# Who computes the low parts of the pooling layer's mixed blocks: VectorE alone, or GpSimd for six of the eight

## The chip, the cores and the metric

One core of a Trainium2 chip runs the kernel. The metric is device time in microseconds (us), the median of several executions. The engines are TensorE (PE in the profile; PEld are its weight loads), VectorE (DVE), ScalarE (ACT), GpSimd (POOL) and SyncE (SP), which issues most of the DMAs. Each engine works through its own queue of instructions in order; semaphores tie the queues together, and an instruction that waits holds up everything behind it in its queue.

## The reference, cut to what matters

The model is a four-layer decoder trunk. Layer 0 and layer 3 are gated linear attention (GLA), layer 1 is sparse attention, and layer 2 is a multi-scale pooling mixer, where the change lies. Each layer is normed on the way in and added to the residual on the way out. There are 512 prompt tokens and 32 sample tokens, 544 in all, and a model width of 1024.

```python
def pool_mixer(h, prefix, start_pos, w_in, w_grp, scale, w_out):
    u, g = _split(h @ w_in, [POOL_WIDTH, POOL_WIDTH])
    ...
    d = jnp.stack(diffs, axis=2).astype(u.dtype)
    y = jnp.einsum('blgc,gcd->blgd', d, w_grp).reshape(B, L, POOL_WIDTH) * scale
    return (y * jax.nn.silu(g)) @ w_out, ext[:, -P:]
```

`diffs` are trailing means over 2, 4, 8 and 16 tokens, less the token itself: one window for each of four groups of 256 channels. A group is mixed by its own 256x256 matrix, scaled, gated by `silu(g)` and then projected by `w_out`.

## The kernel before, in words

**Products in three parts.** A product of two float32 matrices is made from halves: each operand is kept as a high part (rounded to fp32r, a rounded float32 form) and a low part (the operand less its high part), and TensorE makes three matmuls for each pair of 128-row blocks: high by high, high by low, low by high (`product`, lines 794 to 796). Activations lie transposed, 8 blocks of 128 channels by 544 tokens; the token axis is cut in two `PARTS` of 272.

**Weights.** The list `weights` gives the order in which weight blocks are read. SyncE loads each into one of three buffers (`raw`, line 575) as soon as the one before in that buffer has been split; ScalarE makes its high part (`split_hi`, through the helper `copy`, line 1542); GpSimd makes its low part in four pieces of 128x512 (line 758), in the order of the list. For the pooling layer that order is four blocks of `u`, four of the gate `g`, the group matrices `grp`, and four blocks of `out` (256 output channels each, numbered 0 to 3 here).

**The pooling layer's end, where the change is.** In `pooling` of TensorE, after the gate products, the group matrices make the eight mixed blocks `y` (two for each group; two half products of six matmuls for each block, 96 matmuls). The sixteen half products go round eight PSUM banks, so that one takes the bank of the one eight before it, once that has been read. Then `out_proj` makes 16 half blocks of 24 matmuls; the first two blocks (m = 0 and 1, from output weights 0) ask for the low part of mixed block k before their k-th group of three matmuls, by `ready` (line 935).

VectorE, in its own `pooling`, runs a loop over the eight mixed blocks k:
- it waits until the low part of block k-2 has been made (line 2754), because the float32 product lies in one of only two buffers `d_tmp` (they are the tensors `ss_mean` and `ss_y`, and the profile shows them under these names);
- for each part it multiplies the PSUM result by the scale and by the gate into `d_tmp[k % 2]` (line 2757);
- it then makes the low part of block k-1 (line 2763), and in the last round that of block 7 too: `d_tmp` less the high part, 128x544, into `lo`, which the profile names `h_lo`.

ScalarE, between the product and the low part, rounds `d_tmp` to the high part `h_hi` and signals `y_hi` for block k. After the eight roundings it loads another table of functions, makes the high part of output weights 1, and goes on to the input of layer 3. GpSimd has no part in the mixed blocks: in this stretch it splits `grp`, then output weights 0, then output weights 1, each when ScalarE's high part is there. In the two GLA layers GpSimd already makes three of the low parts of the branch (`branch_lo`, line 738).

Of the kernel before, what the change touches and what calls it, by code (L numbers as in the profile page):

```python
# [14 lines left out]
F32 = mybir.dt.float32  # L15
# [3 lines left out]
ALU = mybir.AluOpType  # L19
# [5 lines left out]
KT = D // P  # L25
# [33 lines left out]
KINDS = (0, 1, 2, 0)  # L59
# [24 lines left out]


POOL_PIECES = (0, 1, 3)


class Plan:
# [7 lines left out]
def program(nc, plan, x_prompt, x_sample, state_gla, cache_k, cache_v, cache_idx_k, state_pool, page_table,  # L97
# [5 lines left out]
    with ExitStack() as ctx:  # L103
# [8 lines left out]
        def sig(name, *key, also=(), n=1):  # L112

            s = semaphore(name)
            count[name] = count.get(name, 0) + n
            for k in (key, ("all",)) + tuple(also):
                plan.value[(name,) + k] = count[name]
            return s, n

        def on(name, *key):  # L120

            return semaphore(name), plan.value[(name,) + key] if planned else 1
# [511 lines left out]
        def _(pool):  # L634
# [97 lines left out]
            def branch_lo(L, i):  # L732
# [5 lines left out]
                pool.tensor_tensor(lo[:, k, cols(t)], GLA[L][7][:, i % 4].rearrange("p (k t) -> p k t", k=4),  # L738
                                   hi[:, k, cols(t)].bitcast(F32), ALU.subtract).then_inc(*sig("h_lo_pool", L, t, half))

            for n, key in enumerate(weights):
                if KINDS[key[0]] == 0 and key[1:] == ("out", 1):
                    for i in POOL_PIECES:
                        branch_lo(key[0], i)
                if key[1:] == ("v", 1, 0) and KINDS[key[0]] == 0:
                    gate_weights(key[0])
                if n == 2:
                    other_constants()
                if key == (dsa_at, "q", 3):
                    sample_queries(dsa_at, 0, 0)  # L750
                if key == (dsa_at, "v", 1):
                    sample_queries(dsa_at, 0, 1)
                if key == (dsa_at, "v", 2):
                    sample_queries(dsa_at, 1, 0)
                    sample_queries(dsa_at, 1, 1)
                for x, k in enumerate(pieces(key)):
                    pool.wait_ge(*on("split_hi", key, x * 2 // len(pieces(key)) if n else ("k", x)))
                    pool.tensor_tensor(pair_view(w_lo, key)[:, k], raw_view(key)[:, k],  # L758
                                       pair_view(w_hi, key)[:, k].bitcast(F32), ALU.subtract)\
                        .then_inc(*sig("split", key, x, also=((key,),) if k.stop == items[index[key]][2] else ()))  # L760
                for x in gates_after(key):
                    for k in (2 * x, 2 * x + 1):
                        pool.wait_ge(*on("gate_raw", (key[0], "g", k), 1))
                        pool.tensor_tensor(gate_d[:, k, :], gate_d[:, k, :], rstd[:], ALU.mult)\
                            .then_inc(*sig("gate_mul", key[0], k))

        @block.tensor
        def _(pe):
# [161 lines left out]
            def out_proj(L, between=None):  # L930
                last = L == len(KINDS) - 1

                def ready(k, part):
                    if KINDS[L] == 2:
                        pe.wait_ge(*on("h_lo", L, "y", k))
                    elif KINDS[L] == 0 and part == 0 and k % 4 == 0:
                        pe.wait_ge(*on("h_lo_pool", L, *OUT_PIECES[(1, 3)[k // 4]]))
                        pe.wait_ge(*on("h_lo", (L, "out"), 2, k // 4))
                    elif k == 0 and KINDS[L] == 0:
                        pe.wait_ge(*on("h_lo", (L, "out"), SMP, 1))  # L940
                    elif k == 0:
                        pe.wait_ge(*on("h_lo", (L, "out"), *(QUADS[-2] if part == 0 else (SMP, 1))))
# [1162 lines left out]
        def _(dve):  # L2105
# [596 lines left out]
            def pooling(L):  # L2702
                dve.wait_ge(*on("stores_v", "all"))
                dve.memset(u_p[:, :, 0:PADW], 0.0).then_inc(*sig("u_pad", L))
                dve.wait_ge(*on("u_pad", L))
                link(dve.reciprocal(inv_cnt[:], inv_cnt[:]))
                norm(L)
                hi, lo = H[L % 2]
                dve.wait_ge(*on("pool_small"))
                dve.wait_ge(*on("u_old", L, 1))  # L2710
                for k in range(KT):
                    grp = k // 2
                    w = WINDOWS[grp]
                    tmp = d_tmp[k % 2]
                    if k == 0:
                        f_scaled((L, "u", 0), u_p[:, 0, PADW:], "u", u_new[:, 0, :])
                    if k + 1 < KT:
                        f_scaled((L, "u", k + 1), u_p[:, k + 1, PADW:], "u", u_new[:, k + 1, :])
                    dve.wait_ge(*on("u_placed", L, k))
                    src, src_s = u_p[:, k, :], u_s[:, k]  # L2720

                    for i in range(grp + 1):
                        s = 1 << i
                        dst, dst_s = win[:, i % 2, :], win_s[:, i % 2]
                        dve.tensor_tensor(dst[:, 2 * s - 1:], src[:, 2 * s - 1:], src[:, s - 1:PADW + SEQ - s],
                                          ALU.add).then_inc(*sig("vec_chain", count.get("vec_chain", 0)))
                        link(dve.tensor_tensor(dst_s[:, :, 2 * s:], src_s[:, :, 2 * s:],
                                               src_s[:, :, s:PADW + DQ - s], ALU.add))
                        src, src_s = dst, dst_s
                    if k >= 2:  # L2730
                        dve.wait_ge(*on("d_lo", L, k - 2))
                    dve.scalar_tensor_tensor(out=tmp[:, 0:SEQ], in0=src[:, PADW:], scalar=1.0 / w,
                                             in1=u_p[:, k, PADW:], op0=ALU.mult, op1=ALU.subtract)\
                        .then_inc(*sig("vec_chain", count.get("vec_chain", 0)))
                    dve.tensor_tensor(small_d[:, 0:w - 1], src[:, PADW:PADW + w - 1], inv_cnt[:, 0:w - 1], ALU.mult)\
                        .then_inc(*sig("vec_chain", count.get("vec_chain", 0)))
                    link(dve.scalar_tensor_tensor(out=tmp[:, SEQ:TOK].rearrange("p (b q) -> p b q", b=DB),
                                                  in0=src_s[:, :, PADW:], scalar=1.0 / w, in1=u_s[:, k, :, PADW:],
                                                  op0=ALU.mult, op1=ALU.subtract))

                    dve.tensor_tensor(tmp[:, 0:w - 1], small_d[:, 0:w - 1], u_p[:, k, PADW:PADW + w - 1],
                                      ALU.subtract).then_inc(*sig("d_tmp", L, k))
                    for done in ([k - 1] if k else []) + ([k] if k == KT - 1 else []):
                        dve.wait_ge(*on("d_hi", L, done))
                        dve.tensor_tensor(d_lo[:, done, :], d_tmp[done % 2][:], d_hi[:, done, :].bitcast(F32),
                                          ALU.subtract).then_inc(*sig("d_lo", L, done))
                for k in range(KT):
                    f_scaled((L, "g", k), gate_p[:, k, :], "gate_dve")
                dve.wait_ge(*on("d_lo", L, KT - 1))
                for k in range(KT):  # L2750
                    name = (L, "y", k)
                    dve.wait_ge(*on("gate", L, k))
                    if k >= 2:
                        dve.wait_ge(*on("h_lo", L, "y", k - 2))
                    for part, c in PARTS:
                        dve.wait_ge(*on("proj", name, part))
                        dve.scalar_tensor_tensor(out=d_tmp[k % 2][:, c],
                                                 in0=psum[:, bank_of("proj", name, part), 0:HC],
                                                 scalar=scale_p[:, k:k + 1], in1=gate_p[:, k, c], op0=ALU.mult,
                                                 op1=ALU.mult).then_inc(*sig("y_read", name, part))  # L2760
                    for done in ([k - 1] if k else []) + ([k] if k == KT - 1 else []):
                        dve.wait_ge(*on("y_hi", L, done))
                        dve.tensor_tensor(lo[:, done, :], d_tmp[done % 2][:], hi[:, done, :].bitcast(F32),
                                          ALU.subtract)\
                            .then_inc(*sig("h_lo", L, "y", done,
                                           also=[((L, "out"), t, 1) for t in range(TILES)] if done == KT - 1 else ()))
                resid(L)
# [49 lines left out]
```

## Time and profile before

| what | value |
|---|---|
| median of three runs | 1134.51 us (1131.99 to 1134.9) |
| the profiled execution's own time | 1133.51 us |
| its span in the profile | 1131.8 us |
| busy: TensorE, its weight loads | 97%, 84% |
| busy: VectorE, ScalarE, GpSimd | 59%, 43%, 34% |

The span counts from the first to the last instruction of the profiled execution; the execution's own time is 1.7 us longer. Times such as 824.37 are microseconds from the span's start. A timeline's row may stand for several instructions of one kind that follow each other: the second column is then the time from the first's start to the last's end. Successive matmuls overlap in their last part, so their pace is read from start to start. In square brackets a row says how long the engine had been idle, and what released it.

### The profile page before, as it was taken

Reading aid. Unit: us, or ns where it says so; the run is one execution under the profiler, and the core shown is the slowest. Engines: PE = TensorE matmul, PEld = TensorE weight load, DVE = VectorE, ACT = ScalarE, POOL = GpSimd, SP = SyncE. Lnnn points to the kernel's source line nnn. Section 1 sums busy time; section 2 is a strip of 40 time slices with the busy share of each in tenths; the row PEclk is TensorE's granted clock in tenths of the full one; section 3 lists DMA queues with packets and bytes.
Section 4 is the critical chain, followed back from the end, with each engine's and each line's share of the span. In section 5 each row is a group of like instructions: output and inputs, shape, how many; then the busy total and the mean of one; then the engine's idle time right before and its main releaser. Section 6 shows DMA issues by size and latency. Waiting matters only on the chain. (4 is left out here: it accounts for less than half of the span.)

```text
span 1131.8 us, 25807 instructions
## 1 busy us (share of the span) xinstructions
PE 1096.7 (97%) x10675; PEld 956.1 (84%) x10675; DVE 671.4 (59%) x1235; ACT 489.8 (43%) x959; POOL 388.1 (34%) x327
## 2 busy tenths in 40 slices
PE   8999999899999999999999999999999999999897
PEld 6889887899758987889955599999999889988796
DVE  6462355755999679777454645596455272255642
ACT  6542377642434222222364554332444352367643
POOL 5545132343313423114300045354334245312330
PEclk9999999999999999999999999999999999999999
DMA  5335235142315776883779962232230334344202
GB/s 171 108 113 167 94 112 188 61 124 70 118 41 187 242 256 215 271 290 114 261 300 409 373 205 77 74 112 84 95 113 3 112 106 149 103 131 131 85 28 79
DMA packets 126698, 168.97 MB, mean 149 GB/s; under 512 B 19288, under 2 KB 92288, under 8 KB 126575
## 3 DMA queue, kind: packets, MB, share of 16 engines
q1 hardware_dynamic: 114569, 152.75, 40.5%
q10 hardware_dynamic: 12014, 14.59, 3.9%
q8 instruction: 84, 1.38, 0.5%
q14 instruction: 31, 0.25, 0.1%
HBM read 150.86 MB, written 16.81 MB: 148 GB/s over the span
## 5 line engine op out<-in xcount | busy, mean ns | idle before, releaser
L758 POOL TENSOR_TENSOR w_lo<-raw,w_hi 128x512 fp32r<-128x512 f32 x265 | 357.1, 1380 | 639.5 <-ACT w_hi L1542 639.4
L794 PE MATMUL psum<-h_hi,w_hi 128*128 128x272 f32 x1584 | 462.0, 292 | 7.2 <-DVE h_lo L2476 5.5
L796 PE MATMUL psum<-h_hi,w_lo 128*128 128x272 f32 x1584 | 457.7, 289 | 0.0
L795 PE MATMUL psum<-h_lo,w_hi 128*128 128x272 f32 x1584 | 455.8, 288 | 0.0
L794 PEld LDWEIGHTS psum<-h_hi,w_hi 128*128 128x128 f32 x1584 | 297.3, 188 | 20.7 <-issue 18.7
L795 PEld LDWEIGHTS psum<-h_lo,w_hi 128*128 128x128 f32 x1584 | 297.6, 188 | 0.1
L796 PEld LDWEIGHTS psum<-h_hi,w_lo 128*128 128x128 f32 x1584 | 296.9, 187 | 0.0
L1542 ACT ACTIVATE w_hi<-raw 128x1024 fp32r<-128x1024 f32 (+1 forms) x135 | 133.3, 1033 | 111.8 <-PE psum L796 77.1
L794 PE MATMUL psum<-w_hi,h_hi 128*128 128x512 f32 (+2 forms) x352 | 124.6, 354 | 0.9 <-issue 0.8
L795 PE MATMUL psum<-w_lo,h_hi 128*128 128x512 f32 (+2 forms) x352 | 121.2, 344 | 0.0
L796 PE MATMUL psum<-w_hi,h_lo 128*128 128x512 f32 (+2 forms) x352 | 121.1, 344 | 0.0
L2587 DVE STREAM_TRANSPOSE smp_keys<-smp_keys 128x2048 f32<-128x2048 f32 x32 | 72.7, 2296 | 32.5 <-DMA smp_keys<-in_cache_k_dram 32.1
L2251 DVE TENSOR_TENSOR XT<-psum,XT 128x272 f32<-128x272 f32 x64 | 28.0, 441 | 87.7 <-PE psum L796 87.7
L794 PEld LDWEIGHTS psum<-w_hi,h_hi 128*128 128x128 f32 (+1 forms) x352 | 64.0, 182 | 14.9 <-issue 4.8
L796 PEld LDWEIGHTS psum<-w_hi,h_lo 128*128 128x128 f32 (+1 forms) x352 | 64.1, 182 | 9.1
L795 PEld LDWEIGHTS psum<-w_lo,h_hi 128*128 128x128 f32 (+1 forms) x352 | 64.2, 182 | 8.6 <-issue 0.8
L1542 ACT ACTIVATE h_hi<-XT,gains 128x272 fp32r<-128x272 f32 x48 | 25.1, 523 | 75.0 <-DVE XT L2251 75.0
L1355 PE MATMUL psum<-smp_keys,raw 32*32 32x256 f32 x2048 | 45.4, 385 | 3.7 <-DVE smp_keys L2587 1.9
L2171 DVE TENSOR_TENSOR sq_sum<-sq_sum,sq_new 128x272 f32<-128x272 f32 x54 | 42.3, 784 | 1.5 <-ACT sq_new L1615 1.5
L1355 PEld LDWEIGHTS psum<-smp_keys,raw 32*32 32x32 f32 x2048 | 29.2, 103 | 14.7 <-issue 5.1
L1542 ACT ACTIVATE gla_s_now<-gla_s_now,gla_fac 128x256 f32<-128x256 f32 x64 | 27.3, 497 | 30.6 <-DVE gla_s_now L2356 21.8
L2576 DVE MAX8 dsa_top<-dsa_score_s 32x8 f32<-32x1056 f32 x32 | 39.6, 1238 | 0.8
(332 smaller groups left out, 1368.1 us busy)
## 6 DMA issues: line engine op xcount, KB each, us to landing
smp_keys<-in_cache_k_dram SPq DMA_DIRECT2D x128, 256.0 KB, 4.4
raw<-in_gla_w_in_dram SPq DMA_DIRECT2D x23, 1024.0 KB, 5.9
raw<-in_dsa_w_in_dram SPq DMA_DIRECT2D x17, 1024.0 KB, 5.5
spare<-in_cache_v_dram SPq DMA_DIRECT2D x34, 512.0 KB, 8.1
raw<-in_cache_v_dram SPq DMA_DIRECT2D x30, 512.0 KB, 8.3
gla_s_in<-in_state_gla_dram SPq DMA_DIRECT2D x16, 512.0 KB, 7.3
raw<-in_gla_w_out_dram SPq DMA_DIRECT2D x8, 1024.0 KB, 6.4
out_dram<-gla_s_in ACTq DMA_DIRECT2D x16, 512.0 KB, 3.6
```

The costliest lines, as they stand in the source:

```text
L758: pool.tensor_tensor(pair_view(w_lo, key)[:, k], raw_view(key)[:, k], pair_view(w_hi, key)[:, k].bitcast(F32), ALU.subtract)\
L794: pe.matmul(out, lh, rh, start=start, stop=False)
L795: pe.matmul(out, lh, rl, start=False, stop=False)
L796: return pe.matmul(out, ll, rh, start=False, stop=stop)
L1355: mm = pe.matmul(psum[band(c), 2 + i, 0:2 * P], q_bands[band(i), j, c, bl, :], keys[band(i), :, c, j, :], start=first and j == 0, stop=Fal ...
L1542: return act.activation(out, in_, ACT.Copy, scale=scale)
L2171: dve.tensor_tensor(sq_sum[:, c], sq_sum[:, c], sq_new[:, blocks(L).index((m, part)) % 2, :], ALU.add)\
L2251: dve.tensor_tensor(XT[:, m, c], psum[:, bank_of("proj", name, part), 0:HC], XT[:, m, c], ALU.add)\
L2576: link(dve.max(out=top8[0:m, :], in_=scores))
L2587: dve.transpose(held(s), held(s)).then_inc(*sig("kt_s", L, u))
```

## The change

The low parts of mixed blocks 0 to 5 are made by GpSimd and signalled by a semaphore of their own (`h_lo_pool`); those of blocks 6 and 7 stay on VectorE. In GpSimd's queue the six stand just ahead of the split of output weights 1. TensorE's `ready` and VectorE's wait for block k-2 ask for the semaphore of the engine that makes the block's low part. Buffers, ScalarE's work and all DMAs are as before.

```diff
+MIXED = 6
...
+            def mixed_lo(L, k):
+
+                hi, lo = H[L % 2]
+                pool.wait_ge(*on("y_hi", L, k))
+                pool.tensor_tensor(lo[:, k, :], d_tmp[k % 2][:], hi[:, k, :].bitcast(F32), ALU.subtract)\
+                    .then_inc(*sig("h_lo_pool", L, "y", k))
+
             for n, key in enumerate(weights):
+                if KINDS[key[0]] == 2 and key[1:] == ("out", 1):
+                    for k in range(MIXED):
+                        mixed_lo(key[0], k)
...
                 def ready(k, part):
                     if KINDS[L] == 2:
-                        pe.wait_ge(*on("h_lo", L, "y", k))
+                        pe.wait_ge(*on("h_lo_pool" if k < MIXED else "h_lo", L, "y", k))
...
                     if k >= 2:
-                        dve.wait_ge(*on("h_lo", L, "y", k - 2))
+                        dve.wait_ge(*on("h_lo_pool" if k - 2 < MIXED else "h_lo", L, "y", k - 2))
...
-                    for done in ([k - 1] if k else []) + ([k] if k == KT - 1 else []):
+                    for done in ([k - 1] if k > MIXED else []) + ([k] if k == KT - 1 else []):
                         dve.wait_ge(*on("y_hi", L, done))
```

## Rows read from the trace of the kernel before

**Rows 1.** The page's first part: engine, busy us, share of the span, instructions.
```profile
PE 1096.7 (97%) x10675; PEld 956.1 (84%) x10675; DVE 671.4 (59%) x1235; ACT 489.8 (43%) x959; POOL 388.1 (34%) x327
```

**Rows 2.** Busy time by stretches; behind the engines TensorE's granted clock, DMA share, GB/s.
```profile
822.00:827.00 5.00, 3.80 (x28) 3.39 (x28) 4.14 (x8) 3.03 (x5) 0.00 (x0) 1.00 0.38 116
208.00:212.00 4.00, 2.38 (x19) 2.16 (x18) 2.98 (x5) 1.67 (x3) 3.06 (x3) 1.00 0.00 0
```

**Rows 3.** TensorE's waits from 826 us on: total us, times, longest.
```profile
PE psum L794 <- DVE h_lo L2476: 2.8, 2, 1.7
PE psum L794 <- DVE h_lo L2763: 1.1, 1, 1.1
```

**Rows 4.** TensorE's timeline, 805 to 835 us: start, us, engine, line, operation.
```profile
810.10 0.29 PE L794 MATMUL psum<-pool_d_hi,w_hi 128*128 128x272 f32 x1
...
822.18 0.29 PE L794 MATMUL psum<-h_hi,w_hi 128*128 128x272 f32 x1
...
824.37 0.29 PE L796 MATMUL psum<-h_hi,w_lo 128*128 128x272 f32 x1
825.74 0.36 PE L794 MATMUL psum<-h_hi,w_hi 128*128 128x272 f32 x1 [1.08 <-DVE h_lo L2763]
...
826.06 0.28 PE L796 MATMUL psum<-h_hi,w_lo 128*128 128x272 f32 x1
826.46 0.40 PE L794 MATMUL psum<-h_hi,w_hi 128*128 128x272 f32 x1
```

**Rows 5.** VectorE's timeline, 800 to 835 us.
```profile
813.32 0.50 DVE L2757 SCALAR_TENSOR_TENSOR ss_y<-psum,scale_p,pool_gate 128x272 f32<-128x272 f32 x1 [0.18 <-PE psum L796]
813.91 1.69 DVE L2763 TENSOR_TENSOR h_lo<-ss_mean,h_hi 128x544 fp32r<-128x544 f32 x1
815.69 0.91 DVE L2757 SCALAR_TENSOR_TENSOR ss_mean<-psum,scale_p,pool_gate 128x272 f32<-128x272 f32 x2
...
824.05 0.91 DVE L2757 SCALAR_TENSOR_TENSOR ss_y<-psum,scale_p,pool_gate 128x272 f32<-128x272 f32 x2
824.87 0.72 DVE L2763 TENSOR_TENSOR h_lo<-ss_mean,h_hi 128x544 fp32r<-128x544 f32 x1
825.68 0.73 DVE L2763 TENSOR_TENSOR h_lo<-ss_y,h_hi 128x544 fp32r<-128x544 f32 x1
```

**Rows 6.** ScalarE's timeline, 795 to 835 us.
```profile
816.63 0.66 ACT L1542 ACTIVATE h_hi<-ss_mean 128x544 fp32r<-128x544 f32 x1 [2.11 <-DVE ss_mean L2757]
...
824.99 0.66 ACT L1542 ACTIVATE h_hi<-ss_y 128x544 fp32r<-128x544 f32 x1 [0.97 <-DVE ss_y L2757]
...
826.96 2.01 ACT L1542 ACTIVATE w_hi<-raw 128x1024 fp32r<-128x1024 f32 x2
```

**Rows 7.** GpSimd's timeline, 795 to 840 us.
```profile
799.42 5.04 POOL L758 TENSOR_TENSOR w_lo<-raw,w_hi 128x512 fp32r<-128x512 f32 x4 [8.81 <-ACT w_hi L1542]
812.46 6.02 POOL L758 TENSOR_TENSOR w_lo<-raw,w_hi 128x512 fp32r<-128x512 f32 x4 [8.00 <-ACT w_hi L1542]
828.10 5.29 POOL L758 TENSOR_TENSOR w_lo<-raw,w_hi 128x512 fp32r<-128x512 f32 x4 [9.61 <-ACT w_hi L1542]
```

**Rows 8.** GpSimd's pieces, min/median/max ns: from 812.3, from 815; its groups by shape, line 764.
```profile
L758 POOL TENSOR_TENSOR w_lo<-raw,w_hi x2: 1303/1307/1311, 812.5 to 813.7; 128x512 fp32r<-128x512 f32 x2
...
L758 POOL TENSOR_TENSOR w_lo<-raw,w_hi x3: 1311/1772/1798, 813.7 to 816.7; 128x512 fp32r<-128x512 f32 x3
...
L764 POOL TENSOR_TENSOR dsa_gate<-dsa_gate,rstd 128x544 f32<-128x544 f32 x8 | 10.8, 1355 | 26.3 <-ACT dsa_gate L1542 26.3
```

**Rows 9.** Hand-overs: SyncE's, ScalarE's and GpSimd's timelines around 818, 1062 and 833 us.
```profile
818.51 0.37 SPq L575 DMA_DIRECT2D raw<-in_pool_w_out_dram  x1
...
1062.82 1.13 ACT L1542 ACTIVATE h_hi<-tmp_og 128x512 fp32r<-128x512 f32 x2
...
1064.03 1.28 POOL L738 TENSOR_TENSOR h_lo<-tmp_og,h_hi 128x512 fp32r<-128x512 f32 x1 [1.47 <-ACT h_hi L1542]
...
833.41 0.38 SPq L575 DMA_DIRECT2D raw<-in_gla_w_in_dram  x1
```

## The prediction

> **What bounds the kernel now.** I read the page's busy shares first, then TensorE by stretches, its waits, and the four engines' timelines around the place of the change. TensorE is busy 97% of the span [rows 1], so what counts is whether the change lengthens or shortens one of its gaps. The stage in question is the end of the pooling layer (layer 2). From 810.10 to 822.18 us TensorE makes the sixteen half products of the eight mixed blocks, 96 matmuls in 12.08 us, or 0.126 us each, without a gap; at 822.18 it begins the output projection, whose first half block needs the low part of mixed block k before its k-th group of three matmuls [rows 4]. In 822 to 827 it is busy 3.80 of 5.00 us [rows 2]. The matmul rows show two gaps there: 824.37 to 825.74 and 826.06 to 826.46, less a normal 0.126 each: 1.24 + 0.27 = 1.51 us [rows 4]. The list of waits names the releaser of the first one, the low parts of line 2763 (1.1 us) [rows 3]: block 6's low part comes when VectorE has ended the one that starts at 824.87, block 7's at 825.68 + 0.73 = 826.41 [rows 5], and TensorE starts block 7's group at 826.46. **So the time at which block 7's low part ends (826.41) fixes TensorE from there on.** Its waits after 826 us come to a few us in all, the largest being 2.8 on layer 3's own low parts [rows 3]: all of these are released by work that follows TensorE itself, so a shift at 826 is passed on to the end whole.
>
> **The cadence now.** Per block VectorE makes two products of line 2757 (0.91 us the pair) and one low part (0.71 to 0.73), about 1.63 us in all [rows 5]. ScalarE's rounding (0.66) stands between them [rows 6], and is covered because the low part is taken one block behind. Meanwhile GpSimd splits the weights of the first output block, line 758, from 812.46 to 818.48 in four pieces [rows 7], and then waits until 828.10.
>
> **Removed:** six low parts of line 2763 on VectorE, each some 0.72 us (the first took 1.69) [rows 5]. VectorE's own time there does not matter by itself; only what lies ahead of block 7's low part does.
>
> **Added, with its place:** six subtractions of 128x544 on GpSimd. They stand in its queue behind the split of output weights 0 and ahead of the split of output weights 1. GpSimd's row for the same operation and shape (line 764) is 1355 ns [rows 8]; I take 1.35. The nearest other rows are 1.30 for 128x512 (lower end) and 1.80, pieces that ran beside a VectorE low part (upper end) [rows 8].
>
> **The new wait.** There are two buffers for the products. VectorE's product of block k now waits for GpSimd's low part of block k-2. Queued behind that wait are all later products, and behind them ScalarE's rounding and again GpSimd. Before, the first low part ran at 813.91; now it can't start before GpSimd has done its split.
>
> First the split. Its first two pieces took 1.30 and 1.31 us, the last two about 1.8 [rows 8]; VectorE's first low part is the long one, 1.69 from 813.91, across the border of pieces two and three [rows 5]. So the two engines held each other up when both ran such a subtraction. The products of line 2757 at 813.32 (0.50) ran beside GpSimd with no loss to either [rows 5, 8]. In the changed kernel only such products stand beside the split, so I give it the time of an undisturbed one, 5.04 us as at 799.42 [rows 7]: it ends at 817.50, not 818.48. The Trainium skill, page "SBUF — State Buffer", section "Who interferes with whom", says that a VectorE instruction with two inputs in SBUF contends with a GpSimd instruction that reads SBUF; by that rule too the split gets its 0.98 us back, and the trace's two long pieces agree; a chain without that relief is the first rival below.
>
> Then the chain. Within a quartet the pieces follow at (5.04 - 1.30) / 3 = 1.25 us, 0.05 less than one lasts, so the first GpSimd low part runs 817.46 to 818.81 and the second to 820.11. One round (block k's low part to that of k+2) is: GpSimd to VectorE 0.07; the pair of products 0.91; VectorE to ScalarE 0.03 (815.69 + 0.91 = 816.60, then 816.63) [rows 5, 6]; rounding 0.66; ScalarE to GpSimd 0.08 (1062.82 + 1.13 = 1063.95, then 1064.03) [rows 9]; the low part 1.35. Sum: 3.10 us for two blocks, 1.55 for one, hardly below the 1.63 of now. The 0.07 is not shown as such: GpSimd to SyncE took 0.03 (812.46 + 6.02 = 818.48, then 818.51) [rows 7, 9], and VectorE to TensorE 0.15 (824.87 + 0.72 = 825.59, then 825.74) [rows 4, 5]; I take a value nearer to GpSimd's own row and keep both ends.
> - even blocks: 818.81, 821.91, 825.01;
> - odd blocks: 820.11, 823.21, 826.31.
> Block 7's product waits for block 5's low part: 826.38 to 827.29. Its rounding: 827.32 to 827.98. VectorE does block 6's low part meanwhile, ending at 827.95 or so; block 7's starts at about 828.06 and ends 0.73 later, at **828.79 instead of 826.41: 2.38 us later**. TensorE, which by then has stopped at blocks 4, 5, 6 and 7 (about 4 us instead of 1.5), goes on with 2.4 us of delay.
>
> **Other edits.** The bank reuse in the mixing costs nothing: TensorE's job for block 6 now needs block 2's products read by about 819.4 where it comes to it at 819.2; those few tenths lie ahead of a longer stop. The split of output weights 1 waits, as now, for ScalarE, which ends its last rounding, spends 1.31 us more and then makes the high part (826.96 now [rows 6]): it moves by the same 2.3 us as TensorE, and its first piece (now ready at 829.4) is wanted only after four half blocks of 24 matmuls, 12.1 us after 822.18 plus the gaps. If that cover were gone, one piece, 1.3 us, would be added. The SyncE queue gets the slot of output weights 0 one microsecond earlier, which nothing waits for, and layer 3's first weights (issued at 833.41 [rows 9]) 2.4 us later, as everything else.
>
> **Sum.** 1133.51 (profiled execution, 1.7 over its span) + 2.4 = 1135.9. The median of the runs lies 1.0 above that execution, so by it the result is 1136.9. I predict the middle, 1136.4. Bounds of the step: the chain holds four GpSimd low parts and three hand-overs, so 1.30 us each and 0.03 give 2.38 - 0.20 - 0.12 = 2.1; 1.80 us each, 0.15, and no relief of the split give 2.38 + 1.80 + 0.24 + 0.98 = 5.4.
>
> The Trainium skill's "GPSIMD Engine Reference", section "4.1 Engine selection", advises against this change: it calls GpSimd about twice as slow as VectorE for two-input elementwise work. By its 2, an estimate of 1.44 us for each from VectorE's 0.72, the sum would be 2.7 us; the rows here say 1.88.
>
> **Rivals.**
> - *Slower beyond doubt: GpSimd is held up by VectorE's products.* Place: the products of line 2757, which read the gate and the scale from SBUF. If each GpSimd low part took the 1.80 of the disturbed pieces and the split kept its 6.02, block 7's low part would come 2.38 + 4 x 0.45 + 0.98 = 5.2 us late: 1139.2. It decides from one microsecond over the forecast, +3.4. Against it: the pieces of 1.30 and 1.31 beside two such products [rows 8]. For it: the slow pieces overlap products too, at 815.69 [rows 5]. Chance 0.15.
> - *Faster: VectorE, relieved of 0.72 us a block, runs ahead and TensorE's stop goes.* That is worth at most the 1.51 us: 1133.0 by the median. It needs block 7's low part by 824.8 (822.18 + 7 x 0.377), 4.0 us before my 828.79, so the split would have to end at 813.5, after 1 of its 5 us. Nothing in the rows lets it. Chance 0.05.
> - *The delay is absorbed later.* 2.4 us would have to be regained in a TensorE wait after 826 that does not itself move; the waits there [rows 3] do. That gives 1134.5. Chance 0.08.
> - *The clock.* A longer stop could lower TensorE's clock. In 208 to 212 it was busy 2.38 of 4.00 us at a granted clock of 1.00 (2.4 GHz) [rows 2], about the share expected here. Chance 0.02, inside the first rival's range.
>
> **How the numbers follow.** The forecast has 0.70. About 0.3% (3.4 us) is what a measurement of this kernel can tell from no change, and the runs before spread by 2.9 us, so the forecast's +2.4 will mostly be read as no change: I give 0.60 of its 0.70 to that, 0.09 to slower and 0.01 to faster. The first rival and the clock give slower 0.14 and same 0.03. The other two give same 0.12 and faster 0.01. That makes faster 0.02, same 0.75, slower 0.23. The range goes from 1133.8, just under the low bound of the step on the quickest run shown (1132.0 + 2.1) and with the absorbed case in it, to 1139.2, the first rival.
>
> **What would show it.** Right: the split at 812 lasts about 5.0 us; six GpSimd rows of 1.35 follow it, the first two back to back, the others some 1.55 apart; each VectorE product pair from block 2 on is released by GpSimd; block 7's low part ends near 828.8; TensorE in 822 to 829.5 has some 4 us of gaps at the same clock. Wrong: if the six start before the split has ended, if their rounds are far from 3.1 us, or if TensorE's last group of block 7 starts before 827.5 or after 830.

## The result, and the profile after

The changed kernel takes 1137.97 us (median of 13 runs) against 1133.93 for the kernel before (13 runs): a ratio of 1.0035, 95% interval 1.0024 to 1.0045, so some 4.0 us more. That lies inside the predicted range (1133.8 to 1139.2) and 1.6 us above the predicted time. The profiled execution took 1138.20 us, its span is 1136.5. The busy times hardly moved [rows 1]: a few us from VectorE to GpSimd, and TensorE still at 97%.

```profile
PE 1098.3 (97%) x10675; PEld 957.1 (84%) x10675; DVE 666.9 (59%) x1229; ACT 490.0 (43%) x959; POOL 395.2 (35%) x333
```

Where the time went is seen in the timelines of the stage. In this execution the mixing begins 0.83 us later than in the one of before (VectorE's first product at 812.00, not 811.17); that lies ahead of the change and is the spread of executions, and I take it off in comparisons. Line numbers are 11 higher from the added lines on. GpSimd's timeline, beside [rows 7]:

```profile
813.29 5.02 POOL L769 TENSOR_TENSOR w_lo<-raw,w_hi 128x512 fp32r<-128x512 f32 x4 [8.00 <-ACT w_hi L1553]
818.28 1.36 POOL L746 TENSOR_TENSOR h_lo<-ss_mean,h_hi 128x544 fp32r<-128x544 f32 x1
819.59 1.35 POOL L746 TENSOR_TENSOR h_lo<-ss_y,h_hi 128x544 fp32r<-128x544 f32 x1
821.40 1.36 POOL L746 TENSOR_TENSOR h_lo<-ss_mean,h_hi 128x544 fp32r<-128x544 f32 x1 [0.46 <-ACT h_hi L1553]
...
825.85 1.34 POOL L746 TENSOR_TENSOR h_lo<-ss_y,h_hi 128x544 fp32r<-128x544 f32 x1
831.33 5.01 POOL L769 TENSOR_TENSOR w_lo<-raw,w_hi 128x512 fp32r<-128x512 f32 x4 [4.13 <-ACT w_hi L1553]
```

The split now lasts 5.02 us instead of 6.02, and the first low part follows it at once. VectorE's timeline, beside [rows 5]:

```profile
814.15 0.50 DVE L2768 SCALAR_TENSOR_TENSOR ss_y<-psum,scale_p,pool_gate 128x272 f32<-128x272 f32 x1 [0.18 <-PE psum L807]
819.73 0.91 DVE L2768 SCALAR_TENSOR_TENSOR ss_mean<-psum,scale_p,pool_gate 128x272 f32<-128x272 f32 x2 [5.07 <-POOL h_lo L746]
821.03 0.91 DVE L2768 SCALAR_TENSOR_TENSOR ss_y<-psum,scale_p,pool_gate 128x272 f32<-128x272 f32 x2 [0.40 <-issue]
...
828.11 0.71 DVE L2774 TENSOR_TENSOR h_lo<-ss_mean,h_hi 128x544 fp32r<-128x544 f32 x1
828.91 0.73 DVE L2774 TENSOR_TENSOR h_lo<-ss_y,h_hi 128x544 fp32r<-128x544 f32 x1
```

The second row is the new wait: 5.07 us of idle VectorE, released by GpSimd's low part of block 0. Block 7's low part ends at 829.64, in the frame of before 828.81: 2.40 us later than there. TensorE's timeline, beside [rows 4]:

```profile
820.37 0.36 PE L805 MATMUL psum<-pool_d_hi,w_hi 128*128 128x272 f32 x1 [0.22 <-DVE ss_mean L2768]
...
826.03 0.36 PE L805 MATMUL psum<-h_hi,w_hi 128*128 128x272 f32 x1 [0.84 <-POOL h_lo L746]
...
827.25 0.40 PE L805 MATMUL psum<-h_hi,w_hi 128*128 128x272 f32 x1 [0.61 <-POOL h_lo L746]
...
828.97 0.36 PE L805 MATMUL psum<-h_hi,w_hi 128*128 128x272 f32 x1 [1.07 <-DVE h_lo L2774]
...
829.69 0.40 PE L805 MATMUL psum<-h_hi,w_hi 128*128 128x272 f32 x1
...
830.63 0.43 PE L805 MATMUL psum<-h_hi,w_hi 128*128 128x272 f32 x1
830.86 0.43 PE L806 MATMUL psum<-h_lo,w_hi 128*128 128x272 f32 x1
...
833.96 0.29 PE L805 MATMUL psum<-h_hi,w_hi 128*128 128x272 f32 x1
834.09 0.28 PE L806 MATMUL psum<-h_lo,w_hi 128*128 128x272 f32 x1
```

There are four stops now, at blocks 4 to 7: 1.00, 0.77, 1.23 and 0.27 us, less a normal step, 3.3 us in all. A small one stands ahead of them, in the mixing (first row, 0.37 us), where TensorE waits for a bank that VectorE's late product of block 2 still has to read. Then, with nothing to wait for any more, the matmuls from 830.4 to 833.8 follow each other at 0.23 us instead of 0.126. The windows say why (length; busy time of PE, PEld, DVE, ACT, POOL; then TensorE's granted clock, DMA share, GB/s):

```profile
824.00:826.00 2.00, 1.19 (x10) 0.96 (x9) 0.94 (x3) 1.12 (x2) 1.55 (x3) 1.00 0.12 28
826.00:828.00 2.00, 1.25 (x6) 0.84 (x6) 1.60 (x4) 0.66 (x1) 1.19 (x1) 1.00 0.00 0
828.00:830.00 2.00, 0.91 (x5) 0.73 (x6) 1.55 (x3) 1.76 (x2) 0.00 (x0) 1.00 0.00 0
830.00:834.00 4.00, 4.00 (x22) 4.00 (x21) 0.44 (x1) 2.92 (x5) 2.67 (x3) 0.57 0.00 0
834.00:838.00 4.00, 4.00 (x34) 4.00 (x34) 1.80 (x3) 0.84 (x2) 2.34 (x2) 1.00 0.13 17
```

After six us in which TensorE was busy for 3.35, the clock fell to its lower level (1.2 GHz; the 4 us window has 0.57 as a mean of both levels) and came back at 833.8. From VectorE's first product of the mixing to its last residual addition of layer 2 it is 61.26 us before (811.17 to 872.43) and 65.18 after (812.00 to 877.18): **3.92 us more, of them 2.40 at the stops and 1.52 by the clock.** (Sixteen steps from 830.43 to 833.96 take 3.53 us, where sixteen of 0.126 take 2.0.) Outside this stage nothing changed: 4.69 us between the two profiled executions are 0.83 + 3.92, within 0.1.

### The profile page after: what moved, and what is told of

The parts are those of the page before. It is cut to its first block and busy times, and to the rows that moved or that the text cites. A ratio compares the mean times of both kernels' runs of the same rounds, so it can differ in the third digit from the quotient of the medians.

```text
span 1136.5 us, 25807 instructions
## 1 busy us (share of the span) xinstructions
PE 1098.3 (97%) x10675; PEld 957.1 (84%) x10675; DVE 666.9 (59%) x1229; ACT 490.0 (43%) x959; POOL 395.2 (35%) x333
```

## The experiments

Theory 1: what costs is the place. Block 2's product waits for a GpSimd low part that stands behind the split of output weights 0, and the stop that follows lowers TensorE's clock. Theory 2: what costs is GpSimd's slower subtraction, 1.36 us instead of 0.72. Each kernel was timed in five rounds beside the kernel before. "Stage" is the stretch of 61.26 us above, in the profiled execution.

| kernel | ratio to before (95%) | stage against 61.26 | block 7's low part against before |
|---|---|---|---|
| changed kernel | 1.0035 (1.0024 to 1.0045) | +3.92 | +2.40 |
| a_one_low | 1.0041 (1.0029 to 1.0053) | +4.00 | +3.01 |
| b_four_buffers | 1.0000 (0.9988 to 1.0013) | +0.22 | +0.04 |
| c_filler | 1.0024 (1.0013 to 1.0034) | +2.43 | +2.42 |
| d_vector_padded | 1.0041 (1.0026 to 1.0055) | +4.31 | +2.45 |
| e_mixed_first | 1.0042 (1.0027 to 1.0057) | +3.29 | -0.01 |
| f_246 | 0.9996 (0.9985 to 1.0007) | -1.50 | -1.49 |
| g_35 | 0.9989 (0.9978 to 0.9999) | -1.73 | -1.99 |
| h_none4 | 1.0005 (0.9995 to 1.0015) | -0.71 | -0.71 |
| i_35_two | 0.9996 (0.9986 to 1.0007) | -0.38 | -0.40 |
| j_35_again | 0.9986 (0.9973 to 0.9999) | -1.73 | -1.99 |

### a_one_low: one low part on GpSimd instead of six

```diff
-MIXED = 6
+MIXED = (0,)
```

> The changed kernel, but GpSimd makes the low part of mixed block 0 only; blocks 1 to 7 stay on VectorE. Theory 1 (place in the queue): what costs is that block 2's product waits for a GpSimd low part that stands behind the split of output weights 0. That wait is the same with one low part as with six, so VectorE's row from block 2 on moves as a whole by about 3.1 us (start at 818.9 instead of 815.7 in the frame of before), block 7's low part comes 3.1 us later than before, and TensorE's clock falls again: +3.1 to +4.9 us against before, no better than the changed kernel. Theory 2 (the engine's pace): what costs is that a subtraction lasts 1.35 us on GpSimd instead of 0.72; one of six then leaves a sixth of it, +0.1 to +0.7 us.

Measured: +4.6 us by the ratio, no better than with six. VectorE's timeline:

```profile
819.34 0.91 DVE L2768 SCALAR_TENSOR_TENSOR ss_mean<-psum,scale_p,pool_gate 128x272 f32<-128x272 f32 x2 [5.07 <-POOL h_lo L746]
820.17 0.72 DVE L2774 TENSOR_TENSOR h_lo<-ss_y,h_hi 128x544 fp32r<-128x544 f32 x1
```

The wait is the same 5.07 us, and behind it VectorE's old row runs at its old pace. TensorE's clock falls again. The window:

```profile
830.00:832.00 2.00, 2.00 (x10) 2.00 (x10) 0.44 (x1) 1.99 (x3) 0.44 (x1) 0.50 0.00 0
```

Theory 2 falls: with a sixth of the slow subtractions the cost did not shrink at all.

### b_four_buffers: products in four buffers

```diff
+        y_tmp = (ss_mean[:], ss_y[:], sq_sum[:], sq_new[:].rearrange("p a b -> p (a b)"))
...
-                    if k >= 2:
-                        dve.wait_ge(*on("h_lo_pool" if k - 2 < MIXED else "h_lo", L, "y", k - 2))
+                    if k >= 4:
+                        dve.wait_ge(*on("h_lo_pool" if k - 4 in MIXED else "h_lo", L, "y", k - 4))
```

> The changed kernel with four buffers for the products instead of two, so that the product of block k waits for the low part of block k-4. Theory 1 (hand-over behind the split): products no longer wait for GpSimd in time that matters, the six GpSimd low parts run back to back at 1.31 us from the end of the split (817.5 in the frame of before) to 825.4, VectorE has blocks 6 and 7 done by then, TensorE's stop is about 1.3 us as before and its clock stays at 1.00: -0.4 to +0.5 us against before. Theory 2 (the engine's pace): the six slower subtractions still cost what they did, +2 to +4 us.

Measured: 1.0000. With four buffers the same six slow subtractions, in the same place of the queue, leave block 7's low part where it was before the change (+0.04 us). Products still wait for GpSimd, but later and less: first at block 4, for 2.08 us instead of 5.07, then some 0.4 us each. VectorE's timeline, then GpSimd's:

```profile
818.76 0.91 DVE L2769 SCALAR_TENSOR_TENSOR ss_mean<-psum,scale_p,pool_gate 128x272 f32<-128x272 f32 x2 [2.08 <-POOL h_lo L747]
...
823.54 0.98 DVE L2775 TENSOR_TENSOR h_lo<-sq_sum,h_hi 128x544 fp32r<-128x544 f32 x1
824.44 1.85 DVE L2775 TENSOR_TENSOR h_lo<-sq_new,h_hi 128x544 fp32r<-128x544 f32 x1
```

```profile
822.58 1.36 POOL L747 TENSOR_TENSOR h_lo<-ss_mean,h_hi 128x544 fp32r<-128x544 f32 x1
823.89 1.82 POOL L747 TENSOR_TENSOR h_lo<-ss_y,h_hi 128x544 fp32r<-128x544 f32 x1
```

The last of them took 1.82 us beside VectorE's low parts of blocks 6 and 7, which took 0.98 and 1.85 instead of 0.72 and 0.73: the mutual hold-up of the rows before [rows 8] again. By the ends of the rows they took turns: each of the two low parts ends 0.58 us after the GpSimd subtraction that had begun before it (824.52 after 823.94, 826.29 after 825.71). The Trainium skill's page "SBUF — State Buffer", section "Who interferes with whom", describes such contention between VectorE instructions with two inputs in SBUF and GpSimd's reads of SBUF; these rows agree.

### c_filler: TensorE kept busy while it waits

```diff
+                        fill = {4: 6, 5: 5, 6: 8, 7: 1}.get(k, 0) if KINDS[L] == 2 and (m, part) == (0, 0) else 0
...
+                            for _ in range(fill):
+                                pe.matmul(psum[:, nb, 0:HC], pair_view(w_hi, key)[:, 0, 0:P], H[L % 2][0][:, 0, PARTS[0][1]],
+                                          start=True, stop=True)
                         if ask:
                             ready(k, part)
```

> The changed kernel, with 20 more matmuls of 272 columns on TensorE, whose results nobody reads, put where it stood still: 6, 5, 8 and 1 of them ahead of its waits for the low parts of blocks 4, 5, 6 and 7. Theory 1: the stop set off the fall of the clock to 1.2 GHz that the profile of the changed kernel shows from 830.5 to 833.8; with TensorE kept busy the granted clock stays at 1.00 there, and 1.6 us of the 4.0 go: +2.4 us against before (+1.9 to +2.9). If the fall has another cause (time, load of other engines), it stays, and so do +3.5 to +4.5 us.

Measured: 1.0024, +2.7 us. The low part of block 7 is as late as in the changed kernel, but the stage is 1.49 us shorter. Windows (this execution runs 4.39 us ahead of the changed kernel's):

```profile
822.00:826.00 4.00, 3.90 (x27) 3.24 (x26) 2.77 (x6) 2.77 (x4) 0.83 (x1) 1.00 0.00 0
826.00:830.00 4.00, 4.00 (x34) 4.00 (x34) 1.29 (x3) 3.08 (x6) 3.03 (x3) 1.00 0.02 4
```

The clock stays at 1.00 right through: twenty useless matmuls bought back 1.5 us. The intervals of this ratio and the changed kernel's overlap; the clock in the records of all executions speaks the same way: over the whole span its mean is 0.9957 in 13 runs of the changed kernel, 0.9974 in 12 of this one. It is as low in the other kernels with late low parts or pieces (0.9953 in a_one_low and e_mixed_first, 0.9946 in d_vector_padded) and as high without them (0.9976 in 31 runs of the kernel before, 0.9979 in b_four_buffers).

### d_vector_padded: the same lateness without GpSimd

```diff
-MIXED = 6
+DUM = 448
+MIXED = ()
...
+                    if k in (4, 5, 6, 7):
+                        link(dve.tensor_tensor(win[:, 0, 32:32 + DUM], win[:, 0, 32:32 + DUM], win[:, 1, 32:32 + DUM], ALU.add))
```

> The kernel before in all but one thing: VectorE makes all eight low parts and, behind the products of blocks 4 to 7, one more addition each of 128x448 whose result nobody uses (about 0.6 us each, 2.4 in all). GpSimd has no part in it. Theory 1: block 7's low part comes 2.4 us later, TensorE stands still for about 4 us, and its clock falls as in the changed kernel: +2.4 us for the stop and +1.6 for the clock, +3.5 to +4.5 in all. If the fall hangs on GpSimd's work and not on TensorE's stop, the clock stays at 1.00 and the result is +2.4 us (+2.0 to +2.8).

Measured: +4.6 us by the ratio; in the profiled execution the stage is 4.31 us longer, 2.45 of it the late low part. TensorE's first matmul behind its first stop, and windows:

```profile
823.66 0.45 PE L806 MATMUL psum<-h_hi,w_hi 128*128 128x272 f32 x1 [1.59 <-DVE h_lo L2777]
```

```profile
818.00:822.00 4.00, 4.00 (x31) 3.73 (x30) 3.75 (x8) 1.07 (x2) 0.00 (x0) 1.00 0.96 292
822.00:824.00 2.00, 0.41 (x3) 0.35 (x3) 1.88 (x4) 0.66 (x1) 0.00 (x0) 0.96 0.07 19
824.00:831.00 7.00, 5.52 (x26) 5.23 (x26) 2.94 (x6) 4.68 (x6) 3.26 (x3) 0.52 0.00 0
```

The clock falls here too, earlier and for longer (part of it while TensorE stands still anyway). It falls right behind a single stop of 1.75 us, the one ahead of 823.66: the window to 824 already has 0.96. So the fall hangs on TensorE's stop, not on GpSimd.

### e_mixed_first: low parts ahead of the split

```diff
-                if KINDS[key[0]] == 2 and key[1:] == ("out", 1):
+                if KINDS[key[0]] == 2 and key[1:] == ("out", 0):
```

> The changed kernel with its six GpSimd low parts ahead of the split of output weights 0 instead of behind it; two buffers, as there. If the place behind the split is what held back the chain, the chain now begins at 813.96 (frame of before) and block 5's low part ends at 822.8 instead of 826.3; but then the four pieces of the split run from 822.8 to 827.8, TensorE waits for them instead, and its group of block 7 begins 1.7 us later than before (up to 2.7 if the pieces and VectorE's two low parts hold each other up). So the wait is swapped for another one: +1.5 to +2.8 us with the clock at 1.00, up to +4.4 if the clock falls again. If the place does not matter, the result is that of the changed kernel, with TensorE waiting for low parts.

Measured: 1.0042, or +4.8 us (+3.1 to +6.5), a little above the +4.4 forecast with the clock; in the profiled execution the stage is 3.29 us longer. The wait is swapped for another. Block 7's low part is back where it was (-0.01 us), with two buffers and GpSimd's pace as in the changed kernel, but TensorE now waits for the pieces of the split. GpSimd's timeline, then TensorE's:

```profile
822.54 10.92 POOL L769 TENSOR_TENSOR w_lo<-raw,w_hi 128x512 fp32r<-128x512 f32 x8
```

```profile
823.92 0.36 PE L805 MATMUL psum<-h_hi,w_hi 128*128 128x272 f32 x1 [1.86 <-DVE ss_y L2768]
...
825.58 0.39 PE L805 MATMUL psum<-h_hi,w_hi 128*128 128x272 f32 x1 [0.68 <-POOL w_lo L769]
...
827.31 0.60 PE L805 MATMUL psum<-h_hi,w_hi 128*128 128x272 f32 x1 [0.46 <-POOL w_lo L769]
```

The longest stop, 2.02 us, is the one ahead of 823.92. The view names VectorE's last product there, but that had ended at 823.58; the first piece of the split, 1.27 us from 822.54, ended at 823.81. The clock fell again, here in 826 to 828:

```profile
826.00:828.00 2.00, 1.54 (x8) 1.22 (x8) 0.11 (x1) 1.59 (x2) 2.00 (x2) 0.55 0.00 0
```

GpSimd has five us of split and eight of low parts; one or the other is late.

### f_246, g_35, h_none4: fewer low parts on GpSimd, four buffers

The edits are those of b_four_buffers, with `MIXED` set to (2, 4, 6), to (3, 5) and to none.

> Four buffers, and GpSimd makes only the low parts of blocks 2, 4 and 6, behind the split of output weights 0. Theory 1: VectorE is freed of three low parts, no product waits for GpSimd, though the two engines hold each other up once or twice; block 7's low part comes at about 825.2 instead of 826.4 and TensorE's stop shrinks from 1.5 us to 0.4: -0.6 to -1.3 us against before. If the engines' mutual hold-up eats it, 0.

> Four buffers, and GpSimd makes only the low parts of blocks 3 and 5. GpSimd takes them when its split is over (819.1 and 821.6 in the frame of before), and VectorE's row ends with block 7's low part at about 824.7, when TensorE comes to it: the stop goes, -1.0 to -1.6 us against before. If the hold-up or a wait for the buffers eats it, 0.

> The kernel before with four buffers and all eight low parts on VectorE. There VectorE never waits for a buffer from block 2 on (it is busy without a gap), so two more buffers give nothing: -0.3 to +0.3 us. If the buffers and not the sharing make the gain of the two kernels beside it, this one shows it too.

Measured: g_35 is the first kernel that is quicker than the kernel before, by 1.2 us (0.9989, 0.9978 to 0.9999); f_246 has the shorter stage too, but its ratio can't be told from 1. In g_35's windows TensorE no longer stops at all:

```profile
822.00:826.00 4.00, 4.00 (x34) 4.00 (x33) 3.89 (x8) 2.87 (x5) 1.36 (x1) 1.00 0.96 292
```

h_none4 missed its reason, though not its time: its stage is 0.71 us shorter, and VectorE's timeline shows why.

```profile
823.67 0.71 DVE L2775 TENSOR_TENSOR h_lo<-ss_mean,h_hi 128x544 fp32r<-128x544 f32 x1
824.31 0.90 DVE L2769 SCALAR_TENSOR_TENSOR sq_sum<-psum,scale_p,pool_gate 128x272 f32<-128x272 f32 x2
```

In the kernel before, such a step reads:

```profile
823.24 0.71 DVE L2763 TENSOR_TENSOR h_lo<-ss_y,h_hi 128x544 fp32r<-128x544 f32 x1
824.05 0.91 DVE L2757 SCALAR_TENSOR_TENSOR ss_y<-psum,scale_p,pool_gate 128x272 f32<-128x272 f32 x2
```

A product starts 0.64 us after the start of the low part ahead of it, before 0.81: with two buffers it had to wait for the end of the very instruction in front of it, the low part of block k-2. "Busy without a gap" hid that wait. In the ratio, 1.0005, the 0.7 us can't be seen.

This kernel is also the fairer measure for b_four_buffers, which has four buffers too: beside it the six low parts on GpSimd do cost something, 0.93 us of the stage, with block 7's low part 0.75 us later. The hold-up of the last ones is the likely reason, which no run shows by itself, and the ratios (1.0000 and 1.0005) can't tell the two kernels apart.

### i_35_two and j_35_again: are two buffers enough?

The first has the two buffers of the changed kernel and `MIXED = (3, 5)`; the second is g_35 once more.

> GpSimd makes the low parts of blocks 3 and 5 only, with the two buffers of the changed kernel. If two buffers are enough once GpSimd takes so few that it is free when they come, VectorE's row loses two low parts (1.4 us) and gets back some 0.5 to 1 us in waits of the products of blocks 5 and 7 for GpSimd; block 7's low part ends 0.4 to 0.9 us earlier than before and TensorE's stop shrinks by as much: -0.4 to -0.9 us. If the four buffers are what makes that split pay, the result is 0 or above.

> The kernel with four buffers and blocks 3 and 5 on GpSimd once more, beside the one with two buffers, for a narrower interval: TensorE's stop at the end of the mixing is gone, -1.0 to -1.6 us against before, if the -1.2 of the first time was that and not chance.

Measured: with two buffers 0.9996, with four 0.9986 (0.9973 to 0.9999). In the traces the stage is 0.38 and 1.73 us shorter. With two, products wait for GpSimd once more. The view puts the wait ahead of block 7's product down to nothing ("issue"), but GpSimd's low part of block 5 ends at 822.90, just ahead of it:

```profile
821.54 1.36 POOL L746 TENSOR_TENSOR h_lo<-ss_y,h_hi 128x544 fp32r<-128x544 f32 x1 [1.77 <-ACT h_hi L1553]
```

```profile
822.99 0.91 DVE L2768 SCALAR_TENSOR_TENSOR ss_y<-psum,scale_p,pool_gate 128x272 f32<-128x272 f32 x2 [0.59 <-issue]
```

So in the traces both edits are needed: the buffers alone shorten the stage by 0.71 us, the sharing alone by 0.38, both by 1.73. By the ratios both together are worth 1.2 to 1.6 us, about one part in a thousand, and the two intervals end just below 1; that of i_35_two overlaps them.

## Why the prediction was right or wrong

**Right: the stop, step by step.** In the frame of before, the split ends at 817.5 (813.29 + 5.02 - 0.83 = 817.48; forecast 817.50), block 0's low part at 818.81 (818.81), block 2's at 821.93 (821.91), block 5's at 826.36 (826.31), block 7's at 828.81 (828.79). A round, from one low part to the next but one, takes 821.40 - 818.28 = 3.12 us (3.10). TensorE's stops come to 3.3 us at blocks 4 to 7 and 0.4 at the bank ahead of them (about 4). The bounds that I kept, 2.1 to 5.4, were not needed. Three kernels show what carries this sum: the wait of the products behind the split, by way of two buffers. In a_one_low one low part in that place costs as much as six, in b_four_buffers the six cost nothing against the kernel before, and in e_mixed_first the six ahead of the split leave block 7's low part where it was. The pace of GpSimd, 1.36 us to 0.72, a factor of 1.9, does not carry it. That factor is close to the "~2× slower for 2-input ops" of the Trainium skill's "GPSIMD Engine Reference" (section "4.1 Engine selection").

**Right: no hold-up by products.** The first rival (GpSimd slowed by VectorE's products, 1139.2) is refuted: the split took 5.02 us beside two of them (813.47 and 814.15), and the six low parts took 1.34 to 1.36 us with products of VectorE beside them. Its time came near for another reason. It was luck, in part, that 1137.97 lies in the range: the part above the forecast was there for this rival, not for the clock.

**Wrong: the clock.** The sum left TensorE's clock out, and the fourth rival dismissed it with a chance of 0.02: "In 208 to 212 it was busy 2.38 of 4.00 us at a granted clock of 1.00, [...] about the share expected here." The share was right (3.35 of 6 us) and the conclusion was not: the fall is worth 1.5 us, more than half as much as the stop itself. One stretch at full clock showed only that the clock need not fall. The profiled execution of g_35 makes that plain: there it fell at that very spot of layer 0, in 212 to 217, behind ten us with 7.20 of them busy, where before, with 7.35 of ten, it had not, nor in the changed kernel's, with 7.22. First g_35's windows, then those of the kernel before:

```profile
202.00:212.00 10.00, 7.20 (x58) 6.80 (x57) 6.93 (x15) 5.75 (x9) 6.77 (x5) 1.00 0.00 0
212.00:217.00 5.00, 5.00 (x28) 5.00 (x29) 3.12 (x10) 3.90 (x9) 2.53 (x2) 0.66 0.02 7
```

```profile
202.00:212.00 10.00, 7.35 (x59) 6.93 (x57) 6.94 (x16) 5.76 (x10) 6.76 (x5) 1.00 0.00 0
212.00:217.00 5.00, 4.76 (x36) 4.57 (x36) 3.12 (x9) 4.11 (x10) 2.53 (x2) 1.00 0.01 3
```

With that term the sum is 2.4 + 1.5 = 3.9 us, and the ratio gives 4.0. It moves the result from "no change" (0.75) to about the 0.3% line (0.24% to 0.45%), above which I had put 0.23.

**Right: nothing is absorbed.** The 3.92 us of the stage reach the end whole. **The gain from relieving VectorE** needed the split to be over early; g_35 shows the other way to it, to take only as many low parts as GpSimd has time for after the split: 1.7 us in the stage, a little over the 1.51 that the faster rival named as the most. It needs four buffers as well.

## What to carry to other kernels

Whether moving work to an idle engine paid was decided here by what stands ahead of it in that engine's queue and by how many buffers lie between the two engines, not by the engine's idle share. So find the first item that waits behind the other queue's job, and follow the chain from there. Where a change makes TensorE stop more, add the clock to the sum: a row where a similar stop went unpunished is no proof, and a few useless matmuls in the gap are a cheap way to price it. When an engine's row shows no idle time, look at its pitch as well: a wait for one's own last instruction hides there.

## What the runs showed of the hardware

- TensorE's granted clock fell behind a run of short stops, none longer than 1.23 us (827.61 to 828.97 less a normal step), with 3.35 of 6 us busy, and 1.5 us were lost; in d_vector_padded it fell behind one stop of 1.75 us; in the kernel before, with 1.5 us of stops in that place, it did not fall. At the stops in layer 0 it fell in one of the twelve profiled executions and not in the others.
- Two products on VectorE with one operand in PSUM cost GpSimd nothing (a split of 5.02 us), while two subtractions with both operands in SBUF, one on each engine, hold each other up: 1.82 and 1.85 us instead of 1.36 and 0.73, by the ends of the rows in turns.
- A VectorE instruction that waits for the end of the one just ahead of it starts 0.17 us later than one that doesn't (0.81 against 0.64 us from start to start).
